# Gated linear attention heads: output built features first, squares summed by a product with ones, and the factor taken with Ln and Exp on ScalarE

### What is the reference?

```python
def gla_chunked(q, k, v, logg):            # (B, T, H, DK), v: (B, T, H, DV)
    def step(state, inp):
        qi, ki, vi, gi = inp
        bcum = jnp.cumsum(gi, axis=2)
        inter = jnp.einsum('bhck,bhkv->bhcv', qi * jnp.exp(bcum), state)
        ...
        scores = jnp.einsum('bhik,bhjk,bhijk->bhij', qi, ki, decay)
        out = inter + jnp.einsum('bhij,bhjv->bhiv', scores, vi)
        ...
        return state, out

def hybrid_mixer(h, w_in, w_a2, b_a, gla_out_norm, conv_w, w_out):
    proj = h @ w_in
    ...
    o = gla_chunked(...)
    o = o * lax.rsqrt(jnp.mean(o * o, axis=-1, keepdims=True) + EPS)
    o = (o * gla_out_norm.astype(jnp.float32)).reshape(b_, t_, GLA_WIDTH)
    o = o.astype(h.dtype) * jax.nn.silu(g)
    z = gate_b * causal_dwconv(gate_c * u, conv_w)
    return jnp.concatenate([o, z], axis=-1) @ w_out
```

### Which lines change?

The scores `PT` are stored in full height of 128 partitions (the half that does not belong to a chunk is zero, cleared by VectorE when the stage begins), so that the turned values and the states are the stationary operands and the output of a head comes out with features on the partitions. VectorE multiplies it by the norm's weight and the gate; ScalarE squares it; TensorE sums the squares over the partitions with a product with ones; ScalarE makes the factor with Ln and Exp; VectorE applies it. The turns of the output, VectorE's reductions and GpSimd's powers go. In the list of steps `h0 h1` stand at other places.

```diff
--- before.py
+++ after.py
@@ -82,7 +82,7 @@
 ORDER2 = """
 p p p p p p t0 t1 p t0 t1 p t0 t1 p t0 t1 p t0 t1 k0 k1 p k0 k1 v p k0 k1 p k0 k1 v p k0 k1 p k0 k1 v p k0 k1 p k0
 k1 v p k0 k1 p k0 k1 p k0 k1 p k0 k1 p k0 k1 p k0 k1 p k0 k1 p k0 k1 p k0 k1 p k0 k1 p k0 k1 p s0 s1 p s0 s1 p p
-h0 h1 p h0 h1 p h0 h1 p h0 h1 p h0 h1 p h0 h1 p p p p p p p p p p p p h0 h1 p
+h0 h1 p h0 h1 p h0 h1 p h0 h1 p p h0 h1 p h0 h1 p p p p p p p p p p p h0 h1 p
 """.split()
 
 BANKS2 = {
@@ -852,34 +852,30 @@
         yield
 
     def heads(j):
-
-
         outs = [take(f"h{j}", ("head_out", j, a)) for a in range(2)]
-        at = lambda c: (HALF[c % 2], slice(128 * (c // 2), 128 * (c // 2) + 128))
-        for a, (b, out) in enumerate(outs):
-            pe.wait_ge(*k.read_at(("score2", j, a)))
-            for c in range(8):
-                m = mm(pe, out[at(c)], M.PT[j][HALF[c % 2], 256 * a + 64 * (c // 2):256 * a + 64 * (c // 2) + 64],
-                       M.VT[2 * j + a][HALF[c % 2], 128 * (c // 2):128 * (c // 2) + 128], c < 2, c == 0)
-        m.then_inc(s.head_own, 1)
-        yield
-        pe.wait_ge(s.head_own, j + 1)
-        for c in range(1, 8):
-            sem, v = (s.state[j], c) if c < 6 else k.read_at(("state2", j, c % 2 ^ 1))
-            pe.wait_ge(sem, v)
+        for c in range(8):
+            if c:
+                sem, v = (s.state[j], c) if c < 6 else k.read_at(("state2", j, c % 2 ^ 1))
+                pe.wait_ge(sem, v)
+                for a, (b, out) in enumerate(outs):
+                    mm(pe, out[:, 64 * c:64 * c + 64], M.KX[j][HALF[a], 128 * c:128 * c + 128],
+                       M.QH[j][HALF[a], 64 * c:64 * c + 64], True, False)
+            else:
+                for a in range(2):
+                    pe.wait_ge(*k.read_at(("score2", j, a)))
             for a, (b, out) in enumerate(outs):
-                m = mm(pe, out[at(c)], M.QH[j][HALF[a], 64 * c:64 * c + 64], M.KX[j][HALF[a], 128 * c:128 * c + 128],
-                       False, True)
+                m = mm(pe, out[:, 64 * c:64 * c + 64], M.VT[2 * j + a][:, 128 * (c // 2):128 * (c // 2) + 128],
+                       M.PT[j][:, 512 * a + 64 * c:512 * a + 64 * c + 64], c == 0, True)
                 if c == 7:
                     m.then_inc(k.full[b], 1)
-            if c in (3, 5):
+            if c in (1, 3, 5):
                 yield
         yield
-        yield
-        for a in range(2):
+        outs = [take(f"h{j}", ("head_sq", j, a)) for a in range(2)]
+        for a, (b, out) in enumerate(outs):
             pe.wait_ge(*k.read_at(("head_out", j, a)))
-            b, out = take(f"h{j}", ("head_t", j, a))
-            turn(pe, k, out, M.O[j][a]).then_inc(k.full[b], 1)
+            mm(pe, out, k.ones, M.rs[j][a][:, :], True, True).then_inc(k.full[b], 1)
+        yield
         yield
 
     chains = {"p": proj(), "v": values()}
@@ -1526,15 +1522,20 @@
         for _ in range(3):
             yield
         for a in range(2):
-            b, _ = k.uses.at["head_out", j, a]
-            act.wait_ge(*k.full_at(("head_out", j, a)))
-            act.activation(M.rs[j][a][:, :], k.bank[b], ACT.Square).then_inc(s.head_act[j], 1)
-        yield
+            b, n = k.uses.at["head_out", j, a]
+            act.wait_ge(s.head_dve[j], a + 1)
+            act.activation(M.rs[j][a][:, :], k.bank[b], ACT.Square).then_inc(k.read[b], 1)
+        yield
+        for a in range(2):
+            evict(("head_sq", j, a), M.rs[j][a][:, :], lambda b: b, ACT.Ln, scale=1.0 / 128, bias=k.eps[:, 0:1])
+        for a in range(2):
+            act.wait_ge(*k.read_at(("head_sq", j, a)))
+            act.activation(M.rs[j][a][:, :], M.rs[j][a][:, :], ACT.Exp, scale=-0.5).then_inc(s.head_act[j], 1)
         yield
         yield
         act.wait_ge(*k.unit_done(169 + 24))
         for a in range(2):
-            act.wait_ge(*k.read_at(("head_t", j, a)))
+            act.wait_ge(s.head_dve[j], 3 + a)
             act.activation(k.xh[2 * j + a], M.g[2 * j + a][:, :], ACT.Copy).then_inc(s.y_head, 1)
         yield
 
@@ -2251,10 +2252,16 @@
         dve.tensor_tensor(M.KH[j][:, :], key[:, :], E[:, :], MUL).then_inc(sem, 1)
         for _ in range(4):
             yield
+        if j == 0:
+            dve.wait_ge(s.pt_clear, 2)
         for a in range(2):
-            bank, done = product(("score2", j, a))
-            dve.tensor_tensor(eight(M.PT[j][:, 256 * a:256 * a + 256]), eight(bank[:, 0:256]),
-                              M.m64[:, :].unsqueeze(1).broadcast_to([128, 4, 64]), MUL).then_inc(done, 1)
+            PT4 = M.PT[j][HALF[a], :].rearrange("p (h c t) -> p h c t", h=2, c=8)
+            for h in range(2):
+                bank, done = product(("score2", j, h))
+                m = dve.tensor_tensor(PT4[:, h, a::2, :], bank[HALF[a], 0:256].rearrange("p (m t) -> p m t", m=4),
+                                      M.m64[HALF[a], :].unsqueeze(1).broadcast_to([64, 4, 64]), MUL)
+                if a == 1:
+                    m.then_inc(done, 1)
         yield
 
     def values():
@@ -2282,25 +2289,14 @@
         yield
         yield
         for a in range(2):
+            bank, _ = product(("head_out", j, a))
+            dve.wait_ge(s.gate_act, 2 * j + a + 1)
+            stt(M.O[j][a][:, :], bank, k.col("gla_out_norm_2"), M.g[2 * j + a][:, :], MUL, MUL).then_inc(s.head_dve[j], 1)
+        yield
+        yield
+        for a in range(2):
             dve.wait_ge(s.head_act[j], a + 1)
-            dve.tensor_reduce(M.hs[:, 8 * j + 4 * a:8 * j + 4 * a + 4], four(M.rs[j][a][:, :]), AX.X,
-                              ADD).then_inc(s.head_dve[j], 1)
-        dve.wait_ge(s.head_dve[j], 2)
-        dve.tensor_scalar(M.hs[:, 8 * j:8 * j + 8], M.hs[:, 8 * j:8 * j + 8], 1.0 / 128, 1e-6, MUL,
-                          ADD).then_inc(s.head_dve[j], 1)
-        yield
-        dve.wait_ge(s.head_pool, j + 2)
-        for a in range(2):
-            bank, done = product(("head_out", j, a))
-            dve.tensor_tensor(four(M.O[j][a][:, :]), four(bank),
-                              M.hs[:, 8 * j + 4 * a:8 * j + 4 * a + 4].unsqueeze(2).broadcast_to([128, 4, 128]),
-                              MUL).then_inc(done, 1)
-        yield
-        for a in range(2):
-            bank, done = product(("head_t", j, a))
-            g = M.g[2 * j + a][:, :]
-            dve.wait_ge(s.gate_act, 2 * j + a + 1)
-            stt(g, bank, k.col("gla_out_norm_2"), g, MUL, MUL).then_inc(done, 1)
+            dve.tensor_tensor(M.g[2 * j + a][:, :], M.O[j][a][:, :], M.rs[j][a][:, :], MUL).then_inc(s.head_dve[j], 1)
         yield
         for a in range(2):
             n = 2 * j + a
@@ -2311,6 +2307,8 @@
     cut_tails(dve, k, 2 * 169 + 6)
     join_sums(dve, k, 5, 3)
     dve.wait_ge(*k.unit_done(168))
+    for j in range(2):
+        dve.memset(M.PT[j][:, :], 0.0).then_inc(s.pt_clear, 1)
     chains = {"p": proj(), "v": values()}
     for j in range(2):
         chains.update({f"t{j}": rates(j), f"k{j}": keys(j), f"s{j}": states(j), f"h{j}": heads(j)})
@@ -2525,19 +2523,11 @@
     for j in range(2):
         pool.memset(M.KX[j][:, :], 0.0).then_inc(s.kx_pool, 1)
         pool.wait_ge(s.kx_pool, j + 1)
-    pool.memset(M.hs[:, 16:17], -0.5).then_inc(s.head_pool, 1)
-    pool.wait_ge(s.head_pool, 1)
     for i in range(4):
         cu, Y = M.cu[i % 2], M.Y[4 + i]
         pool.wait_ge(*k.read_at(("in2", 14 + 3 * i)))
         pool.tensor_tensor(cu[:, 2:], cu[:, 2:], M.cg[i % 2][:, :], MUL).then_inc(s.conv_pool, 1)
         pool.wait_ge(s.conv_pool, CONV_POOL[i])
-        if i == 1:
-            for j in range(2):
-                pool.wait_ge(s.head_dve[j], 3)
-                pool.tensor_tensor(M.hs[:, 8 * j:8 * j + 8], M.hs[:, 8 * j:8 * j + 8],
-                                   M.hs[:, 16:17].broadcast_to([128, 8]), ALU.pow).then_inc(s.head_pool, 1)
-                pool.wait_ge(s.head_pool, j + 2)
         if i < 3:
             pool.wait_ge(*k.read_at(("in2", 15 + 3 * i)))
             pool.wait_ge(s.conv_dve, 2 * i + 2)
@@ -2655,9 +2645,9 @@
     M.cg, M.cb = [new("cg", T) for _ in range(2)], [new("cb", T) for _ in range(2)]
     M.B, M.D, M.E, M.QX, M.QH, M.KT = ([new(n, T) for _ in range(2)] for n in ("B", "D", "E", "QX", "QH", "KT"))
     M.KH = M.k
-    M.KX, M.PT = [new("KX", 2048) for _ in range(2)], [new("PT", T) for _ in range(2)]
+    M.KX, M.PT = [new("KX", 2048) for _ in range(2)], [new("PT", 1024) for _ in range(2)]
     M.VT = [new("VT", T), M.v[0], M.v[1], M.v[2]]
-    M.dec, M.hs = new("dec", 16), new("hs", 17)
+    M.dec = new("dec", 16)
     M.O, M.rs = [[M.E[j], M.QX[j]] for j in range(2)], [[M.D[j], M.KT[j]] for j in range(2)]
     return M
 
@@ -2729,8 +2719,7 @@
         s.ml_dve, s.ml_pool = sem("ml_dve"), sem("ml_pool")
         s.y_head, s.y_tail, s.y_head2, s.y_tail2 = sem("y_head1"), sem("y_tail1"), sem("y_head1b"), sem("y_tail1b")
         k.sem2 = s = Box()
```

(54 more changed lines are left out.)

### Where does the old version spend its time?

The page is one execution under the profiler, slowest core; times in us unless marked ns, Lnnn a source line. Parts: engine busy times, 40 slices in busy tenths (PEclk is TensorE's granted clock), DMA queues, the critical chain, the costliest instruction groups (busy, mean ns, idle before and its releaser), DMA issues.

```text
span 1671.1 us, 22108 instructions
## 1 busy us (share of the span) xinstructions
PE 1640.0 (98%) x8680; PEld 1327.1 (79%) x8680; DVE 806.7 (48%) x1308; ACT 684.2 (41%) x1224; POOL 267.1 (16%) x225
## 2 busy tenths in 40 slices
PE   9999999899999999999999999999999999999997
PEld 6777777777888888868888888877877888888887
DVE  5566445466555542365444433447365444443333
ACT  7565447545444442344333332345133533333222
POOL 1221111201322210002222210000020032223000
PEclk9999989999999999999999999999999999999999
DMA  5221000313332233313332333332222233322332
GB/s 197 77 89 40 14 26 26 111 54 114 101 101 89 92 100 97 98 56 115 99 101 89 101 91 94 105 96 89 64 89 89 91 99 102 98 91 86 104 99 78
DMA packets 45287, 148.39 MB, mean 89 GB/s; under 512 B 5193, under 2 KB 8321, under 8 KB 45185
## 3 DMA queue, kind: packets, MB, share of 16 engines
q1 hardware_dynamic: 41760, 142.10, 27.2%
q10 hardware_dynamic: 3424, 4.89, 0.9%
HBM read 144.86 MB, written 2.10 MB: 88 GB/s over the span
## 4 chain that ended last, share of the span: by engine, by line
PE 91%; DVE 4%; ACT 3%; issue 1%; DMA 1%; POOL 0%; DVEq 0%; SPq 0%; ACTq 0%; POOLq 0%
PE bank L257 90%; PE bank L346 1%; DMA raw<-in_w_in 1%; ACT hi L959 0%; DVE lo L1615 0%; ACT sq L978 0%; PE bank L406 0%; DVE acc L1631 0%; PE bank L398 0%; DMA raw<-in_w_out 0%; DVE fx L1666 0%; ACT L989 0%; DVE small L1719 0%; DVE hs L2286 0%; DVE B L2208 0%
## 5 line engine op out<-in xcount | busy, mean ns | idle before, releaser
L1615 DVE TENSOR_TENSOR lo<-raw,hi 128x512 fp32r<-128x512 f32 (+1 forms) x516 | 393.5, 786 | 607.3 <-ACT hi L959 607.0
L257 PE MATMUL bank<-xh,hi 128*128 128x512 f32 x1584 | 614.4, 396 | 6.6 <-issue 2.0
L257 PE MATMUL bank<-xh,lo 128*128 128x512 f32 x1584 | 605.3, 390 | 1.3 <-DVE lo L1615 1.3
L257 PE MATMUL bank<-xl,hi 128*128 128x512 f32 x1584 | 598.0, 390 | 0.0
L959 ACT ACTIVATE hi<-raw 128x512 fp32r<-128x512 f32 (+1 forms) x540 | 321.8, 616 | 464.0 <-PE bank L257 419.7
L257 PEld LDWEIGHTS bank<-xh,hi 128*128 128x128 f32 x1584 | 297.7, 188 | 79.8 <-issue 10.6
L257 PEld LDWEIGHTS bank<-xh,lo 128*128 128x128 f32 x1584 | 298.0, 188 | 64.7 <-DVE lo L1615 2.1
L257 PEld LDWEIGHTS bank<-xl,hi 128*128 128x128 f32 x1584 | 298.2, 188 | 62.9 <-issue 2.0
L257 PE MATMUL bank<-fH,hi 128*128 128x512 f32 (+1 forms) x550 | 210.1, 382 | 0.0
L257 PE MATMUL bank<-fH,lo 128*128 128x512 f32 (+1 forms) x550 | 209.3, 381 | 0.0
L257 PE MATMUL bank<-fL,hi 128*128 128x512 f32 (+1 forms) x550 | 209.3, 381 | 0.0
(11 more groups left out here) (368 smaller groups left out, 1122.0 us busy)
## 6 DMA issues: line engine op xcount, KB each, us to landing
raw<-in_ffn_w_up SPq DMA_DIRECT2D x88, 512.0 KB, 3.4
raw<-in_w_in SPq DMA_DIRECT2D x50, 512.0 KB, 3.5
raw<-in_ffn_w_down SPq DMA_DIRECT2D x48, 512.0 KB, 3.5
raw<-in_ffn_w_gate SPq DMA_DIRECT2D x44, 512.0 KB, 3.4
raw<-in_ffn_w_down SPq DMA_DIRECT2D x24, 384.0 KB, 3.1
raw<-in_w_out SPq DMA_DIRECT2D x16, 512.0 KB, 3.4
x<-in_xt SPq DMA_DIRECT2D x8, 256.0 KB, 6.0
x<-in_xt ACTq DMA_DIRECT2D x8, 256.0 KB, 5.6
```

The source lines that it names most:

```text
L257: return pe.matmul(out, w, x, start=start, stop=stop, skip_group_check=True)
L1615: dve.tensor_tensor(k.lo[i % CUT][:, 0:w], k.raw[u % RAW][:, at:at + w], k.hi[i % CUT][:, 0:w].bitcast(F), SUB).then_inc(k.cut_tail[i % 2], 1)
```

### How long did it take before?

| what | value |
|---|---|
| measured time, median of 3 | 1674.65 us (1672.91 to 1679.76) |
| the profiled execution's own time | 1672.91 us |
| its span in the trace | 1671.1 us |
| TensorE matmul busy | 1640.0 us, 98% |
| VectorE busy | 806.7 us, 48% |
| ScalarE busy | 684.2 us, 41% |
| GpSimd busy | 267.1 us, 16% |
| mean granted TensorE clock | 0.993 |
| chain that ended last | TensorE 91%, VectorE 4%, ScalarE 3% |
| one 128x512 pass of ScalarE from SBUF, Exp for example | 633 ns |
| one 128x512 product of two tensors on VectorE | 680 ns |

### What happened to the run time?

The edit cost 0.54% of the run time.

The kernel after took 1683.39 us (median of 20; 1675.78 to 1694.28), the kernel before, on the same chips, 1673.35 us (median of 20; 1669.0 to 1681.67). The ratio is 1.0054, 95% interval 1.0039 to 1.0069: some 9 us slower by the ratio, 10.0 us by the two medians, where 1682.5 us was forecast. In the traces the span went from 1671.1 to 1683.5 us.

The account below looks back on a forecast made before the run. The prediction took TensorE as the bound: 16.4 us added less 9.9 us removed, net 6.5 us, plus 1.5 us of waiting on 1674.65 us gave about 1682.5 us, between 1676 and 1690.

Parts of the forecast that it names:

- TensorE bounds the stage: Changed stage: TensorE runs almost without a gap, so time of head products between the projection's pieces goes straight into the end.
- The products: Head products on TensorE: 64 records of values by scores, 8.8 us, and 56 with states as weights, 4 us.
- The stated reason: Net addition of 6.5 us on TensorE: products cost by weight load and no longer run two by two in quadrants.
- The rival of the prediction: Head products: full-height weights hide loads, 0.06 us a record, some later waits vanish, about 1670 us; no chance of its own.
- What was taken off TensorE: Old score-value and query-state records, 16 turns and the 1.0 us wait ahead of them: 9.9 us removed.
- The four sums with ones: Head norm on TensorE: sums over 512 columns make 8 records of about 0.45 us, 3.6 us added.
- The chain of four table loads and eight passes: ScalarE's Ln, Ln, Exp, Exp for each of h0 and h1: about 10 us without cutting weights, VectorE held behind.
- the 1.5 us of waiting: TensorE, with work for some 8 to 10 us during ScalarE's table loads and passes, waits 1.5 us.
- VectorE's reductions: Reductions of the old head norm: off the path, so their removal gives nothing.
- another term: TensorE's wait of 1.0 us ahead of the turns, counted within the 9.9 us removed from TensorE.
- GpSimd's powers: Powers of the old head norm: off the path, so their removal gives nothing.
- the eight smaller maskings: Maskings in the changed kernel, said to stay hidden together with the clearing of PT, so no time was added.

### Why was the prediction right in its time and, in the main, its cause, and where its terms were off?

The main cause of the measured slowdown, 1683.39 us against 1673.35 us (ratio 1.0054, 1.0039 to 1.0069), is the new shape of the head products on TensorE: in the traces they take 14.48 us of a 98% busy engine where they took 6.72 us. With the value products alone put back from 128 to 64 rows, and the whole new norm left in, they took 8.11 us and the kernel 1677.22 us, ratio 1.0009 (0.9989 to 1.0029). The 6.4 us between are, by the spacings below, 64 records at 112 in place of 56 ns, 3.6 us, and 20 fewer changes between the two heights at 0.14 us, 2.8 us. The 1.4 us that remain are about what 56 state records cost in pairs, 56 ns each, in place of fours, 27 ns each, as in the kernel before (56 times 29 ns are 1.6 us).

- That TensorE bounds the stage, so that each microsecond inserted between the projection's pieces moves the end: right. The inserted work grew by 7.8 us (17.92 us against 10.15 us with the norm's part and its wait), and the stage by 9.8 us, of which 1.7 us are a stretch at half clock and 0.2 us a new wait; 0.1 us is left over.
- The products, forecast at 8.8 + 4 = 12.8 us by the price of a record of the nearest forms: 14.48 us measured. The term was under-sized by 1.7 us, because it had no price for the change between 64-row and 128-row products. The records themselves came cheaper than forecast, 112 ns for 138 ns and 56 ns for 71 ns. With the two shapes in groups twice as long, 12 of 28 changes went and the products took 12.80 us: 0.14 us for each change, some 3.9 us for all 28, a part of which the prices taken already held.
- The stated reason, that products cost by weight load and no longer run two by two in quadrants, was half right. The full-height value records ran one by one, 112 ns apart; the state records, 64 rows by 128 columns, still ran in pairs, two starting 7 ns apart, and a new pair each 112 ns. Put into that form too, the value records cost the same 0.22 us for four. So it is the height of 128 rows, half of them zeros, and the changes of shape that cost. The Trainium skill, page "TensorEngine Tiling (Array Packing)", section "Key Properties", says that changing the tiling mode drains the engine; the 0.14 us a change agree with it. The Trainium skill, page "TensorE: Matmul & The Clock Gate", section "The mechanism", says that a weight load overlaps matmuls in flight only when it goes to another row group. The pairs agree; the full-height records don't: the load of one is recorded from 1222.784 us on, while the full-height matmul before it, in the same rows, is recorded from 1222.677 to 1223.000 us (its end is modelled). The rival of the prediction, full-height records at 0.06 us with their loads hidden and a time of 1670 us, falls with the measured 112 ns.
- What was taken off TensorE, forecast at 9.9 us: 10.15 us measured. The four sums with ones, forecast at 3.6 us: 3.44 us. The norm's part thus costs TensorE the same as before, 3.43 us with the wait against 3.44 us.
- The chain of four table loads and eight passes, forecast at some 10 us in which ScalarE cuts no weights: 11.9 us in the trace, 1.6 us of them waiting for the sums, and VectorE idle for 10.3 us. But the 1.5 us of waiting put on TensorE for it were 0.2 us: enough pieces had been cut ahead. With Ln and Exp replaced by copies the kernel took 1683.56 us, ratio 1.0055 (1.0033 to 1.0077), no faster than with them.
- VectorE's reductions, said to be off the path: wrong as stated. In the trace before, the chain that ended last goes through the squares (L1531), the reductions (`hs`) and the scaling (L2295) to the turns. The wait of 1.0 us there the prediction counted as another term, so the reductions cost at most that:

```profile
1212.81 0.61 ACT D L1531
1213.43 1.29 DVE hs L2286 x2
1218.87 0.69 DVE E L2295
1219.60 2.45 PE bank L346 x16
```

- GpSimd's powers, the clearing of `PT` (0.91 us twice) and the eight smaller maskings: TensorE waits for none of them, as forecast.
- The total of 1682.5 us was near because two errors cancelled: the products 1.7 us dearer, the wait 1.3 us cheaper. The stretch at half clock, 1.7 us, was not foreseen at all. The forecast added 8.0 us to 1674.65 us; measured were 10.0 us on 1673.35 us, so a base 1.3 us too high helped as well. That part is luck.

Open stays whether that stretch belongs to the change. It lies at the same place of the program in the two traces with the same TensorE program, behind waits of 0.9 and 1.2 us that all five traces have, and is missing in the trace before and in the two with cheaper head products; another stretch at half clock, from 146.6 us, stood in one of them ahead of any changed code. One trace a kernel doesn't settle it. The clock isn't the main cause, though: of the executions whose clock is on record, those with a mean granted clock of 0.996 to 0.997 took 1676.9 us with the kernel after (median of nine) and 1669.2 us before (median of seven), 7.7 us apart, and those at 0.992 took 1684.3 and 1675.5 us (twelve and ten), 8.8 us apart.

### What carries over to other kernels?

Where TensorE is the bound, count small float32 products by how they pack: two 64-row products on the two row halves, into different banks, cost what one full-height product costs, so padding an operand with zeros to 128 rows doubles the price (56 to 112 ns here), and mixing the two heights adds a fixed cost at each change (0.14 us here). Moving reductions between engines with slack, and exchanging turns for sums with ones on TensorE (3.43 us for 3.44 us), was worth nothing here; price the products' shapes first. A chain that keeps both weight-cutting engines from their cuts for 10 us can be nearly free if the pieces cut ahead last that long, so count them before charging a wait.

### What did the runs show of the hardware?

- Float32 records with 64 moving columns: full height 112 ns from start to start; 64 rows by 128 columns in pairs 7 ns apart, a pair each 112 ns, that is 56 ns a record. With 128 moving columns, 64 rows by 64 columns in fours 7 ns apart, four each 109 ns, that is 27 ns a record.
- Behind a change between the two heights the next record started 201 to 205 ns after the last, and the second one, or second pair, 154 to 160 ns after that; by the insertions 0.14 us for each change.
- A 64-row weight load with 128 columns lasts as long as one with 128 rows, 184 against 191 ns, while 64 by 64 lasts 132 ns. The Trainium skill, page "TensorE: Matmul & The Clock Gate", section "LDWEIGHTS (loading the stationary operand)", says that the load time goes by the columns and not by the rows; the trace agrees in that.
